# Three more places for the loads of the experts' weights

### Which function is being tuned?

```python
def hier_moe(n, w_grp, b_grp, w_exp, b_exp, w1, w3, w2):
    ...
    g_logits = (x @ w_grp).astype(jnp.float32) + b_grp.astype(jnp.float32)
    g_idx = jnp.argmax(g_logits, axis=-1).astype(jnp.int32)
    ...
    top_v, top_i = lax.top_k(e_logits, TOP_K)
    gate = jax.nn.softmax(top_v, axis=-1) * g_prob
    ...
    def expert_block(args):
        toks, e = args
        xb = x[toks]
        hb = jax.nn.silu(xb @ w1[e]) * (xb @ w3[e])
        return hb @ w2[e]
    y = lax.map(expert_block, (row_tok.reshape(n_blk, MOE_BLOCK), blk_exp))
    y = y.reshape(R, D).astype(jnp.float32) * row_w[:, None]
    out = jnp.zeros((M, D), jnp.float32).at[row_tok].add(y)
```

### Which lines change?

Three places are added to the 13, each lent by a buffer: the keys' `k_T`, the 8 KB from the start of the last scratch row on, which take in most of `gate_tok`, and the low half of `normed_T`. Load 13 waits for the last attention head's scores, load 14 for the turned tokens of the linear attention, load 15 for the router's logits. What used these buffers during the experts moves: both one-hot matrices are now in the high half of `normed_T`, the router's norm writes its squares to another scratch row, and the scaled copy of the tokens for the extra blocks is no longer made by ScalarE in the routing, but by VectorE under the condition of the extra blocks, from the split copy in `mix_T`.

```diff
--- before.py
+++ after.py
@@ -58,7 +58,8 @@
 CHUNK = UNIT // 2
 RING = 8
 CHUNKS = 5
-SLOTS_OF_LOADS = RING + CHUNKS
+LENT = 3
+SLOTS_OF_LOADS = RING + CHUNKS + LENT
 AHEAD = CHUNKS - 1
 
 GLR_AT = 1536
@@ -281,7 +282,9 @@
 
 
     place = m % SLOTS_OF_LOADS
-    return place if place < RING else RING + (n_chunks + place - RING) % CHUNKS
+    if place < RING or place >= RING + CHUNKS:
+        return place
+    return RING + (n_chunks + place - RING) % CHUNKS
 
 
 def expert_user(m):
@@ -339,23 +342,30 @@
         const_at = a["constants_at"]
         vec_at, n_vec = vector_columns()
 
-        arena = sb("arena", P, SLOTS_OF_LOADS * UNIT)
-        arena_at = nc.sbuf_base - SLOTS_OF_LOADS * UNIT * 4
-        slots = [arena[:, i * UNIT:(i + 1) * UNIT] for i in range(SLOTS_OF_LOADS)]
+        def lent(i, offset):
+
+            return nc.alloc_sbuf_tensor_at(f"lent_{i}", [P, UNIT], F32, offset=offset)[:, :]
+
+        arena = sb("arena", P, (RING + CHUNKS) * UNIT)
+        arena_at = nc.sbuf_base - (RING + CHUNKS) * UNIT * 4
+        slots = [arena[:, i * UNIT:(i + 1) * UNIT] for i in range(RING + CHUNKS)]
         ring = slots[:RING]
         resid = sb("resid", P, TT, D)
         chunks = [Split(*(nc.alloc_sbuf_tensor_at(f"chunk_{i}_{part}", [P, CHUNK], F32R,
                                                   offset=arena_at + ((RING + i) * 2 + j) * CHUNK * 4)
                           for j, part in enumerate(("hi", "lo"))))[:, :] for i in range(CHUNKS)]
         normed = beside("normed_T")
+        lent_normed = nc.sbuf_base - UNIT * 4
         mix_T = split("mix_T", P, DT, T)
         q_T = sb("q_T", P, DT, T)
         k_T = sb("k_T", P, DT, T)
         v_tok = sb("v_tok", P, TT, D)
+        scratch = [sb(f"scratch_{i}", P, 4 * (PAD + T)) for i in range(4)]
         work = by_tile(flat(k_T[:, :, :]))
-        scratch = [sb(f"scratch_{i}", P, 4 * (PAD + T)) for i in range(4)]
+        lent_scratch = nc.sbuf_base - 4 * (PAD + T) * 4
         gate_tok = sb("gate_tok", P, TT, 512)
         attn = sb("attn", P, 3, 512)
+        slots += [flat(k_T[:, :, :]), lent(0, lent_scratch), lent(1, lent_normed)]
         gain_row, final_gain = flat(gate_tok[:, :, :]), flat(attn[:, 0:2, :])
         w_small = scratch[0][:, 0:DT * (N_LOGITS + LOWRANK)].rearrange("p (t n) -> p t n", t=DT)
         result_split = split("result", P, D)[:, :]
@@ -453,7 +463,7 @@
             return lambda x: halves(x)[:, :, 0:half], lambda x: halves(x)[:, :, half:2 * half]
 
         batch = 8 * SLOTS
-        hot_of = [flat(x[:, 0:4, :]).rearrange("p (t s) -> p t s", t=TT) for x in (normed.hi, normed.lo)]
+        hot_of = [flat(normed.hi[:, 4 * i:4 * i + 4, :]).rearrange("p (t s) -> p t s", t=TT) for i in range(2)]
         x_T = [flat(q_T[:, :, :])[:, k * batch:(k + 1) * batch] for k in range(4)] + [
             flat(v_tok[:, :, :])[:, k * batch:(k + 1) * batch] for k in range(4)]
         slot_gate = [stats[:, 40 + i:41 + i] for i in range(2)]
@@ -937,7 +947,7 @@
                 with e.If(more > 0):
                     for b in range(EXTRA):
                         e.wait_ge(*W("extra_gpsimd", "extra_hot", b))
-                        e.wait_ge(*W("work", 1))
+                        e.wait_ge(*W("extra_vector", "extra_tokens"))
                         if b:
                             e.wait_ge(*W("extra_vector", "extra_result", b - 1))
                         for k in range(DT):
@@ -1174,7 +1184,7 @@
                     last.then_inc(*M("turned_hi", key, pair))
 
             def norm(r, dst, gain):
-                room = silus if r[:3] == "ffn" else gain_row
+                room = silus if r[:3] in ("ffn", "rou") else gain_row
                 square_sums(r, resid, room, 0, residual(r, 0))
                 turned_hi(r, dst, gain, DT)
                 square_sums(r, resid, room, 1, residual(r, 1))
@@ -1316,9 +1326,6 @@
                 last.then_inc(*M("routing_scalar", "group_exp"))
                 e.wait_ge(*W("routing_vector", "top_difference"))
                 e.activation(one[:, :, 12:13], one[:, :, 11:12], ACT.Exp).then_inc(*M("routing_scalar", "second_exp"))
-                for t in range(TT):
-                    e.activation(work[:, t, :], resid[:, t, :], ACT.Copy, scale=rms_of("router")[:, t:t + 1]).then_inc(
-                        *M("work", t))
                 e0, e1, d0, d1 = (lb[:, 4 * i:4 * i + 4] for i in range(3, 7))
                 e.wait_ge(*W("routing_vector", "bound_logits"))
                 e.activation(e0, d0, ACT.Exp)
@@ -1986,6 +1993,11 @@
                 gain = vector("norm2_g").unsqueeze(2).broadcast_to([P, DT, SLOTS])
                 more = e.value_load(extra_expert[0:1, EXTRA:EXTRA + 1], min_val=0, max_val=EXTRA)
                 with e.If(more > 0):
+                    e.wait_ge(*W("scattered", pairs - 1))
+                    for t in range(TT):
+                        last = e.tensor_tensor(by_columns(work[:, t, :]), by_rows(work_split.hi[:, t, :].bitcast(F32)),
+                                               by_rows(work_split.lo[:, t, :].bitcast(F32)), ALU.add)
+                    last.then_inc(*M("extra_vector", "extra_tokens"))
                     for b in range(EXTRA):
                         e.wait_ge(*W("extra_tensor", "extra_gathered", b))
                         e.tensor_tensor(flat(x_tokens).rearrange("p (k s) -> p k s", s=SLOTS),
@@ -2266,8 +2278,14 @@
                     e.wait_ge(*W("expert_used", *expert_user(m - SLOTS_OF_LOADS)))
                 elif slot < RING:
                     released(weights.n_mixer - RING + m)
+                elif slot < RING + CHUNKS:
+                    e.wait_ge(*W("chunk_used", base["ffn1_0"] - CHUNKS + m - RING))
+                elif slot == RING + CHUNKS:
+                    e.wait_ge(*W("att_scored", "mix", ATT_HEADS - 1))
+                elif slot == RING + CHUNKS + 1:
+                    e.wait_ge(*W("turned", "gla", 1))
                 else:
-                    e.wait_ge(*W("chunk_used", base["ffn1_0"] - CHUNKS + m - RING))
+                    e.wait_ge(*W("routing_tensor", "logits"))
                 e.dma_start(slots[slot], weights.experts[m]).then_inc(*M(f"slot_loaded_{slot}", m, by=16))
 
             e.dma_start(constants[:, 0:P], a["constants"][:, 0:P]).then_inc(*M("ident_loaded", by=16))
```

### What did one profiled run look like?

One profiled execution on the slowest core, in us unless ns is written; L12 is line 12 of the kernel. 1 busy time (PEld: TensorE's weight loads), 2 busy tenths in 40 slices (PEclk: granted clock), 3 DMA queues, 4 the chain that ended last, 5 costly groups with the idle time before them and its releaser, 6 DMA issues.

```text
span 1956.0 us, 23596 instructions
## 1 busy us (share of the span) xinstructions
PE 1786.6 (91%) x9558; PEld 1360.3 (70%) x9558; DVE 1080.1 (55%) x1468; ACT 764.9 (39%) x1121; POOL 38.1 (2%) x32
## 2 busy tenths in 40 slices
PE   7988799889898889998889999999999798989997
PEld 6856444343343378888779778888888778978886
DVE  5654311111110177777865477777777785547775
ACT  6444211101010154446445454445445644554443
POOL 0000000000000000000300000000000020000000
PEclk9977799999999989999999999999999899999999
DMA  9414399999999965563345246554555434525540
GB/s 337 143 43 151 156 421 421 421 421 421 421 421 421 408 225 194 194 210 126 123 143 179 87 163 194 186 187 153 194 194 173 155 93 166 173 87 171 190 156 33
DMA packets 194976, 428.16 MB, mean 219 GB/s; under 512 B 9888, under 2 KB 136112, under 8 KB 170288
## 3 DMA queue, kind: packets, MB, share of 16 engines
q1 hardware_dynamic: 192976, 422.92, 59.4%
q10 hardware_dynamic: 1888, 3.67, 0.6%
HBM read 425.52 MB, written 1.05 MB: 218 GB/s over the span
## 4 chain that ended last, share of the span: by engine, by line
PE 71%; DMA 13%; DVE 9%; ACT 4%; issue 3%; DVEq 0%; ACTq 0%; SPq 0%
PE loose_banks L557 17%; DMA arena<-in_expert_w 13%; PE loose_banks L561 8%; PE bank L536 8%; PE bank L537 7%; PE bank L538 7%; PE loose_banks L865 6%; DVE chunk_lo L1553 2%; PE loose_banks L536 2%; PE loose_banks L538 2%; PE loose_banks L537 2%; PE loose_banks L902 2%; PE loose_banks L602 1%; ACT chunk_hi L1145 1%; PE loose_banks L842 1%
## 5 line engine op out<-in xcount | busy, mean ns | idle before, releaser
L1553 DVE TENSOR_TENSOR chunk_lo<-arena,chunk_hi 128x1024 fp32r<-128x1024 f32 x416 | 509.6, 1253 | 163.0 <-ACT chunk_hi L1145 160.4
L557 PE MATMUL loose_banks<-normed_T,chunk_hi 128*128 128x512 f32 x1408 | 495.3, 396 | 4.6 <-DVE normed_T L1596 4.6
L1145 ACT ACTIVATE chunk_hi<-arena 128x1024 fp32r<-128x1024 f32 x416 | 424.3, 1051 | 136.7 <-PE bank L538 70.4
L561 PE MATMUL loose_banks<-normed_T,chunk_lo 128*128 128x256 f32 x1408 | 364.6, 279 | 0.0
L557 PEld LDWEIGHTS loose_banks<-normed_T,chunk_hi 128*128 128x128 f32 x1408 | 257.9, 188 | 55.9 <-issue 5.6
L561 PEld LDWEIGHTS loose_banks<-normed_T,chunk_lo 128*128 128x128 f32 x1408 | 265.3, 188 | 15.9
L536 PE MATMUL bank<-chunk_hi,mix_T_hi 128*128 128x512 f32 x512 | 203.0, 396 | 12.5 <-issue 7.0
L537 PE MATMUL bank<-chunk_lo,mix_T_hi 128*128 128x512 f32 x512 | 200.4, 391 | 0.0
L538 PE MATMUL bank<-chunk_hi,mix_T_lo 128*128 128x512 f32 x512 | 200.2, 391 | 0.0
L1384 ACT ACTIVATE scratch<-scratch 128x256 f32<-128x256 f32 x88 | 36.8, 418 | 322.0 <-DVE scratch L2034 322.0
L1968 DVE TENSOR_TENSOR scratch<-scratch,loose_banks 128x512 f32<-128x512 f32 x16 | 11.0, 689 | 228.3 <-issue 214.1
(11 more groups left out here) (330 smaller groups left out, 2418.3 us busy)
## 6 DMA issues: line engine op xcount, KB each, us to landing
arena<-in_expert_w SPq DMA_DIRECT2D x192, 1024.0 KB, 24.1
arena<-in_ffn_w SPq DMA_DIRECT2D x132, 1024.0 KB, 5.3
arena<-in_w_in SPq DMA_DIRECT2D x32, 1024.0 KB, 6.9
arena<-in_xa_wkv SPq DMA_DIRECT2D x16, 1024.0 KB, 5.3
arena<-in_w_out SPq DMA_DIRECT2D x12, 1024.0 KB, 5.7
arena<-in_xa_wq SPq DMA_DIRECT2D x8, 1024.0 KB, 5.0
arena<-in_xa_wo SPq DMA_DIRECT2D x8, 1024.0 KB, 5.0
k_T<-in_mem ACTq DMA_DIRECT2D x2, 1024.0 KB, 4.9
```

Source lines behind the costliest of these rows:

```text
L557: return e.matmul(halves, w.hi[:, k, :], src.both[:, k, :, :], start=(k == 0), stop=(k == DT - 1), skip_group_check=True)
L561: return e.matmul(halves[:, 0, :], w.lo[:, k, :], src.hi[:, k, :], start=False, stop=False, skip_group_check=True)
L1145: e.activation(chunk_part(c, chunks[c % CHUNKS].hi), chunk_source(c), ACT.Copy).then_inc(*M("chunk_hi", c))
L1553: e.tensor_tensor(lo, chunk_source(c), hi.bitcast(F32), ALU.subtract).then_inc(*M("chunk_lo", c))
```

### How fast was the old version?

| What | Value |
|---|---|
| time, median of 3 runs | 1959.76 us |
| profiled execution: own time | 1957.88 us |
| profiled execution: span | 1956.0 us |
| TensorE busy | 1786.6 us (91%) |
| VectorE busy | 1080.1 us (55%) |
| ScalarE busy | 764.9 us (39%) |
| chain that ended last | PE 71%, DMA 13%, DVE 9%, ACT 4% |
| loads of expert weights | 192 of 1024 KB, 24.1 us from issue to landing |
| HBM | 425.52 MB read, 218 GB/s over the span |

### What happened to the run time?

The edit saved 0.55% of the run time.

The kernel takes 1949.22 us, the median of five runs (1947.38 to 1951.19), against 1959.36 us (1959.04 to 1960.78) for the kernel before on the same chip: a ratio of 0.9945, 95% interval 0.9931 to 0.9958. The profiled execution took 1948.13 us, with a span of 1946.3 us.

A forecast was written before the change was run, and what follows sets the result against it. The prediction took DMA to bound the kernel where the change acts, in the expert loads. Three loads of 2.49 us, 7.5 us, come off: 1959.76 - 7.5 = 1952.3 us, range 1950.0 to 1955.0 us.

The forecast's parts named there:

- The full stretch is shorter by three loads: Expert stage, DMA saturated from about 226 us: 176 loads instead of 179, three at 2.49 us each, 7.5 us less.
- The buffers are free in time: Ahead of the experts: two loads leave near 181 us, the third after 193.30 us, all landed by about 200 us.
- The two removed copies of ScalarE and the moved rooms count for nothing: In the routing: two ScalarE copies, 2.17 us, run beside VectorE's chain and count nothing; renamed rooms cost nothing.
- Everything behind the experts only moves earlier by the same amount: From the last expert wait at 666.61 us through the dense stages: all comes 7.5 us earlier, nothing takes it back.
- a low clock in the dense stage: Clock 0.74 from 680 us stays low 20 us longer, costs about 10 us, 1962 us; slower by over 0.2%: 0.03.

### Why was the prediction right in its mechanism and too small in its sum?

- **The full stretch is shorter by three loads: right, and it is the main cause.** The forecast was that three loads of 1.049 MB at 421 GB/s, 2.49 us each, leave the stretch in which the queue is saturated, because it was idle ahead of it, for 7.5 us. From the first expert matmul to the first dense one the kernel took 473.0 and 473.5 us before the change and 465.8 and 466.0 us after it. With nothing undone but the early start of these three loads, the stretch was 473.4 us again and the kernel took 1959.02 us, no different from the kernel before (ratio 0.9996, 0.9987 to 1.0005). What made the kernel faster is thus that three loads go out ahead of the first used slot; the places alone, filled late, bring nothing.
- **The buffers are free in time: right.** The forecast had the three loads landed by about 200 us. Loads 13 and 14 went out at about 178 us and load 15 after the logits at 190 us, all had landed by 200 us, and the first slot was given back at 222.84 us.
- **The two removed copies of ScalarE and the moved rooms count for nothing: right.** With all of these edits and 13 places the kernel took 1958.83 us against 1959.76 us (ratio 0.9994, 0.9985 to 1.0003).
- **Everything behind the experts only moves earlier by the same amount: wrong, and this is the step that failed; the sum had no term for it.** The prediction took the dense stages for a block of fixed length. They are not. In ten traces, five of kernels with 13 early loads and five with 16, they took either 1260.5 to 1261.4 us or 1263.0 to 1264.4 us. In all five of the short ones the granted clock was 1.00, 2.4 GHz, over the first 20 us; in the long ones it was 0.86 to 0.91. In three of these TensorE, which had mostly waited while the residual and the norm were made, had part of its first matmuls at 1.2 GHz; in the other two it fell back to 1.2 GHz once more some 16 us later. This start cost 0.8 to 1.6 us. In four of the five long ones another 1.6 to 1.7 us was lost about 1035 us into the dense stages, where the clock was 0.91 over 20 us and 1.00 in the other six. Of the four traces with 13 early loads and no added delay, three were long (mean of the four 1263.0 us); the two with 16 early loads and no added work were short (mean 1261.1 us), and so was one with a single addition that moved nothing (1260.7 us). The difference of the means, 1.9 us, and the 7.4 us of the experts make 9.3 of the 10.1 us.
- **That position is the reason is supported, but not shown.** What differs between the kernels is where the first dense matmul stands against the last stretch of low clock ahead of it: this began 10.5 to 11.1 us before it in the three traces with 16 early loads and no effective delay, and 11.2 to 12.0 us before it in the four with 13 and no added work. From 11.5 us on the dense stages were long, up to 12.9 us. With VectorE work added ahead of the dense stages of the kernel after, four additions moved their first matmul by 1.1 us, the low stretch then began 12.0 us before it, and the dense stages took 1263.9 us; six moved it by 2.8 us, the low stretch began 13.7 us before it, and they took 1261.0 us. Both had been forecast so before they ran. But there is one trace of each, and the unchanged kernel before differs by as much between two traces (1260.5 and 1264.4 us). The times don't settle it: 1953.2 us with four additions, 1952.0 us with six, against 1949.2 us, and the intervals (0.9946 to 0.9973 and 0.9945 to 0.9973 of the kernel before) overlap; the execution traced with six took 1954.1 us, the one with four 1953.2 us. One addition moved the first dense matmul by nothing. Four in the kernel before moved it by 1.2 to 1.6 us; its dense stages, forecast some 2.5 us shorter, stayed long at 1263.1 us, and the low stretch began 12.9 us before them.
- **The clock was named, with the wrong sign.** The prediction had a low clock in the dense stage as the way to a slower kernel, about 10 us of it. It was the kernels with 13 early loads that mostly had low clock behind the start of the dense stages, in three traces of four, and the long dense stages took 2.8 us more than the short ones in the mean.
- **The range was too narrow.** Its lower end, 1950.0 us, left 2.3 us below the sum. The three runs of the kernel before that were known lay within 1.4 us. In later runs the same kernel took from 1955.4 to 1962.4 us. The start of the experts alone went from 218.1 to 222.5 us over ten traces, with nothing changed in what TensorE does ahead of it. In the first pair of traces this chance made 3.3 us of the difference, while the kernel before happened to have one of its short dense stages there.
- The Trainium skill, page "TensorE: Matmul & The Clock Gate", part 1, says that the hardware's look at TensorE's activity runs free of the kernel, so that one kernel meets the gate differently from run to run. By that rule the same kernel would differ in its stages without any change; the traces agree, with 1260.5 and 1264.4 us for the dense stages of one and the same kernel.

What stays open: about 0.8 us of the 10.1 us is in none of these terms, less than one trace differs from the next. With one or two traces for each kernel the share of executions that fall on the long side is not known; that it is larger with 13 early loads is argued from three traces out of four against none out of three, and from the measured medians. Why the loss at 1035 us goes mostly, but not always, with the one at the start is not known either.

### What carries over to other kernels?

Where a stage is bound by DMA and the queue is idle just ahead of it, each further load that can be issued in the idle stretch takes its own transfer time off the stage: here 2.49 us for each load of 1.049 MB by the rate in the windows, and 7.4 us for three in the traces. Look for buffers that are dead only during that stage, and ask when the last reader lets go of them; the point where the saturated stretch begins is the deadline. And leave the stages behind a shift a tolerance of their own: where TensorE went idle and started again, the same dense stages took 1260.5 to 1264.4 us here, so a range needs that much on both sides. One trace of each kernel can't tell such a difference from the change: take a second trace of an unchanged kernel first.

### What did the runs show of the hardware?

In single traces the dense stages did not follow a delay of their start one way: with 1.1 us of delay they took 1263.9 us, with 2.8 us 1261.0 us, without any 1260.9 and 1261.4 us. At about 1035 us into the dense stages a clock of 0.91 instead of 1.00 over 20 us came with a loss of 1.6 to 1.7 us in four traces. The same program, up to the same matmul, needed between 218.1 and 222.5 us. In two traces of the kernels as they were before and after the change, a window in the mixer, ahead of anything that the change touches, had a clock of

```profile
130.00:140.00 10.00, 10.00 (x32) 5.55 (x32) 3.40 (x8) 4.26 (x13) 0.00 (x0) 0.59 0.00 0
```

before and

```profile
130.00:140.00 10.00, 6.34 (x32) 3.89 (x31) 6.29 (x15) 4.20 (x13) 0.00 (x0) 0.92 0.00 0
```

after, with 32 matmuls in each (of the same loop, though not the same ones): busy 10.00 us at 0.59, 6.34 us at 0.92. The ten traces give no sign that this is the change's doing; a single pair of them would have given it 3.3 us.
